# Third mixer of a two-layer trunk: score banks released singly, minima in two halves, gates divided by the row sums on GpSimd

## What was changed

Scores: the first bank of a pair is filled once the first two exponentials of job n - 2 are done, the second once all four are; each bank's scores are announced by themselves. Minima: two instructions of 512 columns in place of one of 1024, and the exponentials wait for their half. Gates: VectorE inverts the four row sums two slots ahead (invert_c), GpSimd multiplies the gates by them (gate_over_sums, 128x256 values, into one of two buffers), and VectorE makes one product of 256 columns with the output bank in place of four of 64. The first loads of merge weights, six DMAs in one slot, are issued two a slot in three slots. The other mixers are as before.

```diff
     s_PT = [sem("dma_probs_transposed_%d" % i) for i in range(4)]
     s_V = sem("pv_done")
     s_O = sem("o_merged")
+    s_rd = sem("row_sums_inverted")
+    s_zr = sem("gates_over_row_sums")
     s_Od = sem("u_bc")
     s_pj = sem("projected")
     s_ev = sem("projection_copied")
...
     sql = f32(32)
     rsl = f32(32)
     gsub = f32(128)
+    o_gq = top[0]
     gq = f32(256)
     gkv = f32(128)
     nsk = f32(8)
...
     sqj = b16(384)
     oj = b16(4, 128)
     lamb = vf32(o_rt, 256)
+    zr = [vf32(o_sqj + 768, 4, 64), vf32(o_gq, 4, 64)]
     fT = vf32(o_sqj, 128)
     M0 = top[0]
 
...
             for b in ((pair, (pair + 2) % 4) if st == "a" and hd < 2 else (pair,)):
                 if b in pair_free:
                     fs, fk = pair_free[b]
-                    pe.wait_ge(fs.h, fs.at(*fk))
+                    pe.wait_ge(fs.h, fs.at(*(fk + ("first",) if fs is s_P else fk)))
             if st == "c":
                 kvh, g = hd // 4, hd % 4
                 for half in range(2):
                     ps = PS(pair + half)
+                    if half == 1 and pair in pair_free and pair_free[pair][0] is s_P:
+                        pe.wait_ge(s_P.h, s_P.at(*pair_free[pair][1]))
                     for part in range(2):
                         pe.matmul(ps, ident, bC[:, part, hd, :].unsqueeze(1).broadcast_to([128, 2, 256]), start=part == 0, stop=part == 1)
                     if s == 0 and half == 0:
...
                         k0 = (i - 1) * 128 + lo
                         mm = pe.matmul(ps[:, t2 * 256 + lo:(t2 + 1) * 256], q, kr[0][kvh * 64:kvh * 64 + 64, k0:(i + 1) * 128],
                                        start=False, stop=True, skip_group_check=True)
-                mm.then_inc(s_S.h, s_S.mark(l, n, p))
+                    mm.then_inc(s_S.h, s_S.mark(l, n, half))
                 pair_free[pair] = (s_P, (l, n))
                 return
             i = tile_of(st, s)
...
             st, hd, s = JOBS[n]
             last = len(pieces(JOBS[n])) - 1
             if st == "c":
-                act.wait_ge(s_T.h, s_T.at(l, n, 0))
                 wait_turned(act, l, n, 0)
                 src = PSP(PAIR[n]).rearrange("p (a b) -> p a b", b=256)
                 dst = PB[slot4(n)].rearrange("p (a b) -> p a b", b=256)
                 for i4 in range(4):
+                    if i4 % 2 == 0:
+                        act.wait_ge(s_T.h, s_T.at(l, n, i4 // 2))
                     ins = act.activation(out=dst[:, i4, :], in_=src[:, i4, :], func=AF.Exp, scale=-1.0, bias=mn4[:, n % 2, i4:i4 + 1],
                                          accum_out=dB[:, d_col(n) + i4:d_col(n) + i4 + 1])
+                    if i4 == 1:
+                        ins.then_inc(s_P.h, s_P.mark(l, n, "first"))
                 ins.then_inc(s_P.h, s_P.mark(l, n))
                 return
             N = (tile_of(st, s) + 1) * 128
...
 
             st, hd, s = JOBS[n]
             if st == "c":
-                dve.wait_ge(s_S.h, s_S.at(l, n, 0))
                 if n - NA - NB >= 2:
                     dve.wait_ge(s_P.h, s_P.at(l, n - 2))
-                dve.tensor_reduce(out=mn4[:, n % 2, :], in_=PSP(PAIR[n]).rearrange("p (a b) -> p a b", b=256), axis=AX.X, op=ALU.min
-                                  ).then_inc(s_T.h, s_T.mark(l, n, 0))
+                for half in range(2):
+                    dve.wait_ge(s_S.h, s_S.at(l, n, half))
+                    dve.tensor_reduce(out=mn4[:, n % 2, 2 * half:2 * half + 2], in_=PS(PAIR[n] + half).rearrange("p (a b) -> p a b", b=256),
+                                      axis=AX.X, op=ALU.min).then_inc(s_T.h, s_T.mark(l, n, half))
                 return
             pair = PAIR[n]
             for p, (m, c0, w) in enumerate(pieces(JOBS[n])):
...
                                                op0=ALU.mult, op1=ALU.add)
             ins.then_inc(s_O.h, s_O.mark(l, gi))
 
+        def invert_c(n):
+
+            k = n - NA - NB
+            dve.wait_ge(s_P.h, s_P.at(l, n))
+            if k >= 2:
+                dve.wait_ge(s_zr.h, s_zr.at(l, k - 2))
+            dve.reciprocal(out=d1[:, 4 * (k % 2):4 * (k % 2) + 4], in_=dB[:, d_col(n):d_col(n) + 4]).then_inc(s_rd.h, s_rd.mark(l, k))
+
         def bc_scale(n):
 
             st, hd, s = JOBS[n]
...
                     dve.wait_ge(s_ua.h, s_ua.at(l, 3, 1))
             dve.wait_ge(s_nw.h, s_nw.n)
             dve.wait_ge(s_Od.h, s_Od.n)
-            c = d_col(n - 3 if st == "b" else n)
+            if st == "c":
+                k = n - NA - NB
+                dve.wait_ge(s_zr.h, s_zr.at(l, k))
+                dve.tensor_tensor(out=UB[side][:, 4 * s:4 * s + 4, (hd % 2) * 64:(hd % 2 + 1) * 64],
+                                  in0=PS(bank, 256).rearrange("p (k c) -> p k c", c=64), in1=zr[k % 2], op=ALU.mult
+                                  ).then_inc(s_Od.h, s_Od.mark(l, st, hd, q4))
+                return
+            c = d_col(n - 3)
             dve.reciprocal(out=rdB, in_=dB[:, c:c + 4]).then_inc(s_nw.h, s_nw.mark())
             dve.wait_ge(s_nw.h, s_nw.n)
             for k in range(4):
-                i = tile_of(st, s - 3 + k) if st == "b" else 4 * s + k
+                i = tile_of(st, s - 3 + k)
                 ins = dve.scalar_tensor_tensor(out=UB[side][:, i, (hd % 2) * 64:(hd % 2 + 1) * 64], in0=PS(bank)[:, k * 64:(k + 1) * 64],
                                                scalar=rdB[:, k:k + 1], in1=z[:, i, z0:z0 + 64], op0=ALU.mult, op1=ALU.mult)
             ins.then_inc(s_Od.h, s_Od.mark(l, st, hd, q4))
...
             for j in DUE.get(n - 1, []):
                 if JOBS[j][0] == "c" or (JOBS[j][0] == "b" and j % 4 == 3):
                     bc_scale(j)
+            for j in DUE.get(n + 1, []):
+                if JOBS[j][0] == "c":
+                    invert_c(j)
 
             if n <= NJ and ("lat", 15) in units_before(n):
                 dve.wait_ge(s_st.h, s_st.at(l, 15))
...
         z_load(pool, l, 0)
         ring_load(pool, l, 2)
 
+    def merge_part(pool, l, c, br):
+        wb = c % 2
+        pool.dma_start(out=WG[wb][:, :, br, :], in_=AP(win_d, l * D_ * IN_TOTAL + OFF["g"] + br * 1024 + c * 128,
+                                                       [[IN_TOTAL, 128], [128 * IN_TOTAL, 8], [1, 128]])
+                       ).then_inc(s_w1[wb].h, s_w1[wb].mark(l, c, by=16))
+        pool.dma_start(out=WB[wb][:, :, br, :], in_=AP(wbr_d[br], l * 512 * D_ + c * 128, [[D_, 128], [128 * D_, 4], [1, 128]])
+                       ).then_inc(s_w1[wb].h, s_w1[wb].mark(l, c, by=16))
+
     def merge_load(pool, l, c):
 
-        wb = c % 2
         if c >= 2:
             pool.wait_ge(s_g.h, s_g.at(l, 12 * (c - 2) + 11))
         for br in range(3):
-            pool.dma_start(out=WG[wb][:, :, br, :], in_=AP(win_d, l * D_ * IN_TOTAL + OFF["g"] + br * 1024 + c * 128,
-                                                           [[IN_TOTAL, 128], [128 * IN_TOTAL, 8], [1, 128]])
-                           ).then_inc(s_w1[wb].h, s_w1[wb].mark(l, c, by=16))
-            pool.dma_start(out=WB[wb][:, :, br, :], in_=AP(wbr_d[br], l * 512 * D_ + c * 128, [[D_, 128], [128 * D_, 4], [1, 128]])
-                           ).then_inc(s_w1[wb].h, s_w1[wb].mark(l, c, by=16))
+            merge_part(pool, l, c, br)
 
     def out_load(pool, l, k):
 
...
                                          in1=szg[hd // 2][:, t0:t0 + 4, (hd % 2) * 128:(hd % 2 + 1) * 128], op=ALU.mult)
             ins.then_inc(s_ua.h, s_ua.mark(l, hd, half))
 
+        def gate_over_sums(n):
+
+            st, hd, s = JOBS[n]
+            k = n - NA - NB
+            z, z0 = gate_of(st, hd)
+            pool.wait_ge(s_rd.h, s_rd.at(l, k))
+            pool.wait_ge(s_post.h, s_post.at(l, ("cz", hd // 4, 7)))
+            if k >= 2:
+                pool.wait_ge(s_Od.h, s_Od.at(l, "c", JOBS[n - 2][1], JOBS[n - 2][2]))
+            pool.tensor_tensor(out=zr[k % 2], in0=z[:, 4 * s:4 * s + 4, z0:z0 + 64],
+                               in1=d1[:, 4 * (k % 2):4 * (k % 2) + 4].unsqueeze(2).broadcast_to([128, 4, 64]), op=ALU.mult).then_inc(s_zr.h, s_zr.mark(l, k))
+
         w_in(Wlat, OFF["b_lat"], 416).then_inc(s_wl.h, s_wl.mark(l, by=16))
         pool.dma_start(out=wqb, in_=AP(wqb_d, l * 256 * 768, [[768, 128], [128 * 768, 2], [1, 768]])).then_inc(s_wu.h, s_wu.mark(l, by=16))
         pool.dma_start(out=wkvb, in_=AP(wkvb_d, l * 128 * 1024, [[1024, 128], [1, 1024]])).then_inc(s_wu.h, s_wu.mark(l, by=16))
...
             if n <= NJ:
                 for u in units_before(n):
                     post(u)
+            for j in DUE.get(n + 1, []):
+                if JOBS[j][0] == "c":
+                    gate_over_sums(j)
             for j in DUE.get(n - 4, []):
                 if JOBS[j][0] == "a" and j % 8 == 7:
                     a_u(j)
...
             if n == NA + NB + 8:
                 pool.wait_ge(s_V.h, s_V.at(l, NA + NB - 1))
                 pool.wait_ge(s_pj.h, s_pj.at(l, ("cz", 1, 7)))
-                merge_load(pool, l, 0)
```

(2 more changed lines are left out.)

## What the kernel has to compute

```python
def sliding_window_attention(q, k, v, sinks, rel_table):
    ...
    s = jnp.einsum('bnqhgd,bnkhd->bnhgqk', qb, kb) * scale      # 128 queries x 256 keys a block
    s = jnp.where(mask[None, :, None, None], s + bias, NEG)
    sink = jnp.broadcast_to(sinks.astype(jnp.float32).reshape(SW_KV_HEADS, SW_GROUP, 1, 1), s.shape[:-1] + (1,))
    pm = jax.nn.softmax(jnp.concatenate([s, sink], axis=-1), axis=-1)[..., :-1]
    o = jnp.einsum('bnhgqk,bnkhd->bnqhgd', pm.astype(v.dtype), vb)
    return o.reshape(B, S, SW_WIDTH)
...
y = (gates[:, :, 0] * ((oa * jax.nn.silu(a_z)) @ w_br_a[l])
     + gates[:, :, 1] * ((ob * jax.nn.silu(b_z)) @ w_br_b[l])
     + gates[:, :, 2] * ((oc * jax.nn.silu(c_z)) @ w_br_c[l]))
```

## Where the time went without the edit

| slowest core, profiled | busy us | share of the span |
|---|---|---|
| PE (TensorE matmuls) | 2129.6 | 82% |
| ACT (ScalarE) | 1346.6 | 52% |
| DVE (VectorE) | 1341.4 | 52% |
| POOL (GpSimd) | 1079.6 | 42% |

### One profiled run, no edit

One profiled execution on the slowest core, in us unless ns is written; L12 is line 12 of the kernel. 1 busy time (PEld: TensorE's weight loads), 2 busy tenths in 40 slices (PEclk: granted clock), 3 DMA queues, 4 the chain that ended last, 5 costly groups with the idle time before them and its releaser, 6 DMA issues.

```text
span 2583.0 us, 50788 instructions; the slowest of 8 cores (2560.2 to 2583.0 us)
## 1 busy us (share of the span) xinstructions
PE 2129.6 (82%) x15114; PEld 1131.2 (44%) x15114; DVE 1341.4 (52%) x3010; ACT 1346.6 (52%) x2942; POOL 1079.6 (42%) x1930
## 2 busy tenths in 40 slices
PE   1678998776779889998977789887776897999898
PEld 0244555453454334443333555554544532444343
DVE  3346666677644632223562566666676455222265
ACT  3266776677756612223334677676777664222243
POOL 3133645644451035543561546365524401455343
PEclk9999998798889989998779999997969998999999
DMA  9748987789979866644954687878998787367144
GB/s 219 116 84 122 148 139 142 127 149 164 153 118 134 144 78 61 71 51 107 181 151 80 96 144 126 142 143 141 158 166 157 116 145 122 38 78 82 56 140 143
DMA packets 970948, 318.52 MB, mean 123 GB/s; under 512 B 925580, under 2 KB 954680, under 8 KB 970296
## 3 DMA queue, kind: packets, MB, share of 16 engines
q1 hardware_dynamic: 828432, 264.52, 54.2%
q0 software_dynamic: 140672, 49.16, 18.4%
q10 hardware_dynamic: 1576, 1.59, 0.3%
HBM read 137.81 MB, written 25.18 MB: 63 GB/s over the span
## 4 chain that ended last, share of the span: by engine, by line
PE 56%; DVE 9%; issue 9%; SPq 9%; DMA 6%; POOL 6%; ACT 4%; DVEq 0%; POOLq 0%; ACTq 0%
PE ps L596 13%; PE ps L603 6%; PE ps L670 5%; DMA arena<-arena 5%; SPq L1645 5%; DVE arena L1099 5%; PE ps L642 4%; PE ps L615 4%; PE ps L787 3%; PE ps L683 3%; PE ps L818 2%; PE ps L742 2%; PE ps L676 2%; PE ps L690 2%; ACT arena L945 1%
## 5 line engine op out<-in xcount | busy, mean ns | idle before, releaser
L1099 DVE TENSOR_SCALAR_CACHE_REDUCE arena<-ps 128x1024 f32<-128x1024 f32 (+7 forms) x512 | 494.6, 987 | 349.6 <-PE ps L794 87.7
L787 PE MATMUL ps<-arena 96*128 96x512 bf16 (+1 forms) x960 | 295.2, 382 | 100.9 <-DVE arena L1099 93.1
L596 PE MATMUL ps<-arena 128*128 128x512 bf16 x1536 | 366.0, 381 | 14.7 <-SPq L568 14.7
L951 ACT ACTIVATE arena<-arena 128x1152 bf16<-128x1152 f32 (+15 forms) x256 | 306.5, 1198 | 124.0 <-DMA arena<-arena 80.3
L945 ACT ACTIVATE arena<-arena 128x1152 bf16<-128x1152 f32 (+15 forms) x256 | 305.6, 1197 | 81.6 <-DVE arena L1099 77.2
L1278 DVE SCALAR_TENSOR_TENSOR arena<-arena,ps 128x512 f32<-128x512 f32 x192 | 132.0, 687 | 383.7 <-ACT arena L1002 380.6
L1002 ACT ACTIVATE arena<-ps 128x512 f32<-128x512 f32 x192 | 114.6, 597 | 414.3 <-PE ps L603 414.3
L1099 DVE TENSOR_SCALAR_CACHE_REDUCE arena<-ps,arena 128x128 f32<-128x128 f32 (+7 forms) x256 | 206.1, 816 | 167.7 <-PE ps L794 63.2
L1427 POOL TENSOR_TENSOR arena<-arena 128x512 f32<-128x512 f32 x96 | 121.9, 1270 | 303.0 <-ACT arena L890 302.6
L683 PE MATMUL ps<-arena 128*128 128x256 bf16 x1536 | 197.3, 286 | 51.1 <-DMA arena<-w_in 26.2
L596 PEld LDWEIGHTS ps<-arena 128*128 128x128 bf16 x1536 | 150.8, 98 | 197.6 <-issue 18.3
(11 more groups left out here) (190 smaller groups left out, 3621.2 us busy)
## 6 DMA issues: line engine op xcount, KB each, us to landing
arena<-w_in POOLq DMA_DIRECT2D x68, 256.0 KB, 7.1
arena<-x SPq DMA_DIRECT2D x32, 512.0 KB, 11.7
arena<-arena SPq DMA_TRANSPOSE x716, 3.8
x_scr<-arena SPq DMA_DIRECT2D x16, 512.0 KB, 3.4
arena<-x_scr SPq DMA_DIRECT2D x16, 512.0 KB, 4.1
out<-arena SPq DMA_DIRECT2D x16, 512.0 KB, 3.2
u_scr<-arena SPq DMA_DIRECT2D x14, 512.0 KB, 3.4
arena<-u_scr SPq DMA_DIRECT2D x14, 512.0 KB, 6.8
```

The costliest lines, as they stand in the source:

```text
L596: pe.matmul(PS(pg), WG[wb][:, kc, br, :], hT[:, kc, tb * 512:(tb + 1) * 512], start=kc == 0, stop=kc == 7)
L787: mm = pe.matmul(ps[:, 0:b - a], q, kr[hd % 2][p0:p0 + K, a:b], start=True, stop=True)
L951: act.activation(out=PB[slot4(n)][:, 0:N], in_=SB[s_slots(n)[0]][:, 0:N], func=AF.Exp, scale=-1.0, bias=mn[:, 4 * (n % 4) + last:4 * (n % ...
L1099: dve.tensor_scalar(out=buf[:, c0:c0 + w], in0=PSP((pair + 2 * p) % 4)[:, 0:w], scalar1=0.0, scalar2=start, op0=ALU.add, op1=ALU.min, accu ...
```

## Expected

The third mixer was taken as bound by TensorE, a transfer, then the ring of scores, minima and exponentials. Savings of 6, 2, 1 and 1 us a layer, 20 in all, less 4, took 2584.6 to 2568 us; range 2545 to 2650.

## Measured

The edit saved 0.67% of the run time.

The changed kernel took 2571.28 us (median of 13 runs, 2555.41 to 2772.93) against 2580.34 us before (13 runs, 2575.29 to 2793.96). The ratio is 0.9933, with a 95% interval of 0.9912 to 0.9954: faster by 0.7%, some 17 us. Some executions of either kernel are disturbed and take up to some 8% longer; they are in the medians and left out of the ratio.

What follows compares the result with a forecast made beforehand.

Steps and rivals of the forecast that it cites:

- Jobs with a projection: Third mixer, jobs every 3.65 us with TensorE as limit: perhaps 0.1 us gained each, 1 us from twelve.
- The last twelve jobs: End of each third-mixer layer, no projection: single banks take 2.7 us a job to 2.2, saving 6 us.
- The single gate product: VectorE in the last twelve jobs: one product in place of four cuts 2.25 us a job to about 1.9.
- The eight other jobs without projection: Third-mixer jobs without projection besides the last twelve: perhaps 2 us saved a layer.
- a transfer stall: Around 845 us the chain hangs 9.92 us on a transfer; only transfers that start earlier could move that.
- Less 4 us because the DMA engines fill up: Taken off the 20 us total: DMA engines, 80% busy at the present pitch, fill up.
- GpSimd's product: Gates times inverted sums, 256 columns a job: about 0.64 us, with two slots of time for it.
- late gate products: Way to a slower time: GpSimd's product comes late behind its DMA issues and stalls VectorE; slower had chance 0.04.
- the fixed part of the half minima: Way to a slower time: halved minima cost 0.5 us on each of 64 jobs, about 2617 us; slower 0.04.

## Afterwards

### Why the prediction was right

The prediction was 2568 us with a range of 2545 to 2650, within 2% of before; measured were 2571.28 us and a ratio of 0.9933 (0.9912 to 0.9954). It took 16 us off one execution of 2584.6 us, while the median before was 2580.34; the fair comparison is the saving, 16 us forecast and some 17 measured. The main cause is that scores, minima and exponentials now go by single banks. Before, scores, minimum, exponentials and the scores of the job two later formed a ring over one pair of banks, 5.4 us for two jobs, with ScalarE busy for only 64% of the time. With single banks handed over and the minima halved, and the gates as before, the kernel had the ratio 0.9937 (0.9921 to 0.9954), as good as the whole gain. How much of that is the hand-over and how much the halved minima was not tried.

- **Jobs with a projection are bound by TensorE at 3.65 us and gain about 0.1 us each.** Right as to what binds; they came at 3.68 us before and after, so they gained nothing.
- **The last twelve jobs go from 2.7 to 2.2 us and save 6 us.** The mechanism was right, the size too small: over the last eleven steps the pitch fell from 2.78 to 2.04 us, 8.1 us a layer. The prediction says that the busiest engine binds, with TensorE at about 2.0 us, and then takes 2.2 us without a reason; measured is 1.95 us a job, with TensorE busy without any gap (7.50 of 7.50 us), ScalarE able to do 1.80 us and VectorE waiting 0.17 us a job for scores. VectorE's parts, taken one behind the other, overlap at the ends and fit into that time. A second part the prediction did not have: TensorE's granted clock from job 20 to 31 rose from 0.92 to 0.99. Before, jobs at full clock took 2.65 us and the others 2.86; at full clock after they took 2.02, so some 1.2 of the 8.1 us go with the clock.
- **The single gate product matters since VectorE would be next.** Right: with only the bank hand-over and the half minima VectorE repeated without a gap every 2.25 us and the jobs came at 2.30 us; the product of 256 columns (418 ns, for four that took 860 ns) brought 2.04 us. It also shortened the end of the stage by about 2.3 us, from 14.5 us to 12.2. By itself it could do nothing for the jobs, for it is not in the ring: with the gates alone, and the weight loads as early as before, the ratio was 1.0 (0.9969 to 1.0032). On top of single banks, with these loads early, stage and end together fell from 112.7 to 108.1 us; in the changed kernel as it is the late loads (below) eat most of that, and it has 111.8.
- **The eight other jobs without projection save 2 us, since a transfer stall eats the rest.** The stall was named and its growth was not. The first fourteen jobs gained 3.6 us, and from job 13 to 16 all of it was lost again (9.4 to 13.0 us). Five loads of 512 KB, of merged inputs, go ahead of the transposes of probabilities on SyncE's queue; the faster jobs run into them. With these loads issued six jobs later, beside the slow jobs with projections, the stage of the changed kernel fell from 99.6 to 93.5 us; the same move in the kernel before left its stage at 107.7 us (ratio 1.0001). So with the loads late the change is worth 14.2 us a layer in the stage, and as it is it keeps 8.0 of them.
- **Less 4 us because the DMA engines fill up.** The place was wrong in part. In the last jobs they do fill, from 74% to 96%, but these jobs beat the forecast; a transfer held them up once, in the step to job 28 (3.2 us). The loss lies at the burst of loads.
- **GpSimd's product costs 0.64 us with two slots of time, and does no harm.** It takes 0.612 us and VectorE hardly waits for it (1.3 us). What the prediction missed is a side effect: these products, which wait for the row sums, stand in GpSimd's program ahead of the loads of merge weights, and push them from 813 to 824 us to 827 to 840 us (cores 0 to 2), onto the burst; the split over three slots adds some 4 us of this. With the loads unsplit and ahead of the first product the stage fell from 99.6 to 95.9 us and the ratio to 0.9899 (0.9863 to 0.9936). In the kernel with the gates alone the late loads made it slower, ratio 1.0029 (1.0011 to 1.0046), and the early ones took that back.
- **Slower because of late gate products and the fixed part of the half minima.** Did not come. The 0.5 us a job had no row behind it. A minimum over 512 columns takes 690 ns, over 1024 it took 1223, so halving adds 157 ns a job, 10 us over 64 jobs if it lay on the path, not 32; with TensorE as the limit it does not lie there.

The sum came out near in part by luck, for its errors cancel. A layer had 2 us too little for the last jobs, 3 us too much for the jobs before them (these gained nothing in sum, 73.3 and 73.4 us up to job 20) and 2 us set aside for the DMA engines in the wrong place.

### What to carry to other kernels

Where engines hand one buffer round and none is full, add up the ring before the engines: handing over half a buffer as soon as it is free, with the minima halved to match, brought 16 us here, and lightening VectorE, which was not in the way, nothing by itself. Once the ring is open, the same lightening pays, for VectorE is then the limit. When a stage gets faster, look at what it meets next: bursts of transfers that meet its own belong beside its slow parts. When jobs speed up, compare the granted clock of the stretches too, before the whole gain is put down to the chain. And on an engine whose instructions go in order, a new waiting instruction delays every DMA issue behind it; put issues that nothing holds ahead of it.

### What the runs showed of the hardware

- VectorE's minimum over f32 in PSUM took 690 ns for 512 columns and 1223 ns for 1024: 1.04 ns a column and 157 ns besides. The Trainium skill, "VectorE: DVE Perf Modes", sections Specifications and Mode 1x, gives 0.96 GHz and one result a cycle for f32 and PSUM operands. An estimate from these two is 1.04 ns a column, and the measured slope agrees with that.
- Loads issued by GpSimd lengthened a wait for transposes issued by SyncE: the stretch from job 13 to 16 took 2.3 us less once they were issued earlier and in one slot instead of three, with nothing else changed. The Trainium skill, "DMA: Bandwidth & Descriptors", section Issuing engines are not separate DMA queues, says that DMAs of all issuing engines run on the same 16 DMA engines and interleave; this agrees.
- One load of 512 KB took 10.8 us from issue to landing (median of five) on core 0 of the changed kernel, with the weight loads beside it, and 6.3 us with the loads six jobs later.
- TensorE's granted clock from job 20 to 31 was 1.00 in fifteen of 16 stretches of the changed kernel, where TensorE had no idle time from job 21 to 26, and 0.99 or 1.00 in six of 16 before, where it was idle for 1.4 to 2.9 us there.
